# Post-norm squares added up elementwise before the sum over partitions, and a reordered opening

## The diff under test

For the four post-norms the squares of chunks 0 to 6 are added elementwise into one 128x544 tile, on VectorE in norm 1 and on GpSimd in norms 3, 5 and 7. TensorE sums that tile and the square of chunk 7 over partitions: two groups of 4 matmuls where there were eight. Norm 2 stays as it was. At the opening 9 filler matmuls stand ahead of the sample's transposes where 20 stood; VectorE scales the sample tile before it copies the sample's transposes, takes token tile 1 over from ScalarE, and takes tile 3 ahead of its last two scalings; PE's waits follow.

```diff
+        GATHERED = {1: sq_acc_first[:, :], 3: rows_in[:, 0:T], 5: sq_acc_late[:, :], 7: rows_in[:, 0:T]}
...
+        def gather_squares(eng, order, n, sq, ms):
+            for m in ms:
+                eng.wait_ge(sq_ready, squares_before(n) + m + 1)
+                if m > 1:
+                    eng.wait_ge(sq_gathered, gathered_before(n) + m - 1)
+                order(eng.tensor_tensor(GATHERED[n], GATHERED[n], sq[m % 2], ALU.add), sq_gathered)
...
+            def gathered_sum(n):
+                pe.wait_ge(sq_gathered, gathered_before(n) + DC - 2)
+                if n > 1:
+                    pe.wait_ge(root_ready, n - 1)
+                for q in range(4):
+                    ins = pe.matmul(b4[32 * q:32 * q + 32, 0:TQ], mean_d[:, :], GATHERED[n][:, q * TQ:(q + 1) * TQ], start=True, stop=False)
+                order(ins, sq_used)
...
# expanded_norms (norms 3 and 5)
-                stay_busy(3, idle)
+                gathered_sum(n)
+                stay_busy(2, idle)
                 square_sum(n, DC - 1, sq)
...
# opening, PE
-            stay_busy(20)
+            stay_busy(9)
...
-                stay_busy(6 if t == 1 else 2, b4)
+                stay_busy(4 if t == 1 else 2, b4)
...
-            pe.wait_ge(x_rooted, NT + 1)
+            pe.wait_ge(xt_ready, 2)
             turn_tokens(3)
-            stay_busy(4, b4)
+            stay_busy(8, b4)
...
# project_out, PE
-                        if 2 * i + j:
-                            square_sum(n, 2 * i + j - 1, sqm)
...
                 turn_pages(DB * NPG - 2)
+                gathered_sum(n)
                 square_sum(n, DC - 1, sqm)
...
# ffn, PE
-                        elif half:
-                            square_sum(n, 0, sqf)
...
-                            if half:
-                                pe.wait_ge(sq_ready, t * 2 + (squares_before(n) + m))
-                                for q in range(4):
-                                    ins = pe.matmul(b4[32 * q:32 * q + 32, 0:TQ], mean_d[:, :],
-                                                    sqf[(m - 1) % 2][:, q * TQ:(q + 1) * TQ], start=False, stop=False)
-                                ins.then_inc(sq_used, 1)
...
+                gathered_sum(n)
                 square_sum(n, DC - 1, sqf)
...
# square, ACT
+                if n in GATHERED:
+                    if m >= 3:
+                        act.wait_ge(sq_gathered, gathered_before(n) + m - 2)
+                    activate(sq[m % 2] if m else GATHERED[n], src, ACT.Square, sq_ready)
+                    return
...
# opening, ACT
-            take_tokens(1, 2)
+            take_tokens(2, 3)
             act.wait_ge(raw_ready[0], landed[0])
             weight_quarter(0, x_rooted)
-            take_tokens(2, 3)
...
# opening, DVE
-            dve.wait_ge(xt_turned, 1)
-            order(dve.tensor_copy(xT[:, :, 0:NS], b6[:, 0:DC * NS].rearrange("p (c t) -> p c t", c=DC)), xt_ready)
...
             for t in range(NT):
                 if t == 3:
                     dve.wait_ge(xt_turned, 4)
                     order(dve.tensor_copy(gains[:, :, :], b7[:, 0:DC * 8].rearrange("p (c t) -> p c t", c=DC)), gain_ready)
+                    take_tokens(3, 5)
                 scale_tile(t)
+                if t == 0:
+                    dve.wait_ge(xt_turned, 1)
+                    order(dve.tensor_copy(xT[:, :, 0:NS], b6[:, 0:DC * NS].rearrange("p (c t) -> p c t", c=DC)), xt_ready)
+                    take_tokens(1, 2)
...
# project_out of E_OUT, DVE, behind the split and ahead of the pairing
+                        gather_squares(dve, order, 1, sqm, ((), (1,), (2, 3), (4, 5))[i])
...
             project_out(E_OUT)
+            gather_squares(dve, order, 1, sqm, (DC - 2,))
...
# ffn and its callers, POOL
+                    gather_squares(pool, order, 5, sqm, range(1, DC - 1))
...
+            gather_squares(pool, order, 3, sqf, range(1, DC - 1))
...
+            gather_squares(pool, order, 7, sqf, range(1, DC - 1))
```

More of the change, by code:

```diff
@@ L258, in build_program @@
         sums_t = sb("sums_t", [P, 5, T], at=R0 + (DC + 2) * T * 4)
+        sq_acc_late = sb("sq_acc_late", [P, T], at=R0 + (DC + 7) * T * 4)
         class Expanded:
@@ L308, in build_program @@
         place["at"] = sin_at
+        sq_acc_first = sb("sq_acc_first", [P, T], at=sin_at)
         qds, inner_s = sb("qds", [P, RH, NS]), sb("inner_s", [NS, RH, NS])
@@ L412, in build_program @@
         h_hi, h_ready, ht_ready = sem("h_hi"), sem("h_ready"), sem("ht_ready")
-        sq_ready, sq_used = sem("sq_ready"), sem("sq_used")
+        sq_ready, sq_used, sq_gathered = sem("sq_ready"), sem("sq_used"), sem("sq_gathered")
         root_ready, rec_ready, rstd_ready = sem("root_ready"), sem("rec_ready"), sem("rstd_ready")
@@ L425, in build_program @@
         xs_ready, XS_AFTER = gain_ready, 1
-        sample_ev, SAMPLES_AFTER = xt_ready, 2
+        sample_ev, SAMPLES_AFTER = xt_ready, 3
         squared, SQUARES_AFTER = sem("swapped"), 2 * RH
@@ L508, in squares_before, with sums_before, sums_after, gathered_before @@
             return DC * SQUARED_NORMS.index(n)
+        GATHERED = {1: sq_acc_first[:, :], 3: rows_in[:, 0:T], 5: sq_acc_late[:, :], 7: rows_in[:, 0:T]}
+        def sums_before(n):
+            return sum(2 if m in GATHERED else DC for m in SQUARED_NORMS if m < n)
+        def sums_after(n):
+            return sums_before(n) + (2 if n in GATHERED else DC)
+        def gathered_before(n):
+            return (DC - 2) * sum(m < n for m in GATHERED)
+        def gather_squares(eng, order, n, sq, ms):
[4 more added lines that the diff above has]
+                order(eng.tensor_tensor(GATHERED[n], GATHERED[n], sq[m % 2], ALU.add), sq_gathered)
         def queries_of(t, j):
@@ L939, in _ @@
             pe.wait_ge(tile_in[4], 16)
-            pe.wait_ge(x_rooted, NT + 3)
+            pe.wait_ge(x_rooted, NT + 1)
             turn_tokens(4)
@@ L944, in _ @@
             turn_normal(1)
-            pe.wait_ge(xt_ready, 2)
-            pe.wait_ge(x_rooted, NT + 4)
+            pe.wait_ge(xt_ready, 3)
+            pe.wait_ge(x_rooted, NT + 3)
             meet(pe, order, 0)
@@ L1489, in square @@
             def square(n, m, src, sq):
-                if squares_before(n) + m >= 2:
-                    act.wait_ge(sq_used, squares_before(n) + m - 1)
+                if n in GATHERED:
[3 more added lines that the diff above has]
+                    return
+                if m >= 2:
+                    act.wait_ge(sq_used, sums_before(n) + m - 1)
                 activate(sq[m % 2], src, ACT.Square, sq_ready)
             def root(n):
-                act.wait_ge(sq_used, squares_before(n) + DC)
+                act.wait_ge(sq_used, sums_after(n))
                 if n > 1:
@@ L2024, in scale_tile, with take_tokens @@
                 order(dve.tensor_scalar(xn[0:rows, t, :], xin[0:rows, t, :], xrec[0:rows, t:t + 1], None, ALU.mult), x_scaled)
-            dve.wait_ge(xt_turned, 1)
-            order(dve.tensor_copy(xT[:, :, 0:NS], b6[:, 0:DC * NS].rearrange("p (c t) -> p c t", c=DC)), xt_ready)
+            def take_tokens(t, after):
+                dve.wait_ge(xt_turned, after)
+                for n in range(2):
+                    order(dve.tensor_copy(xT[:, 4 * n:4 * n + 4, NS + (t - 1) * P:NS + t * P], gemm[t % 2][:, n, :].rearrange("p (c t) -> p c t", c=4)),
+                          xt_ready if n else None)
             for t in range(NT):
@@ L2031, in _ @@
                     order(dve.tensor_copy(gains[:, :, :], b7[:, 0:DC * 8].rearrange("p (c t) -> p c t", c=DC)), gain_ready)
+                    take_tokens(3, 5)
                 scale_tile(t)
+                if t == 0:
+                    dve.wait_ge(xt_turned, 1)
+                    order(dve.tensor_copy(xT[:, :, 0:NS], b6[:, 0:DC * NS].rearrange("p (c t) -> p c t", c=DC)), xt_ready)
+                    take_tokens(1, 2)
             for k in range(DC):
                 if k < 3:
-                    dve.wait_ge(x_rooted, NT + (2, 5, 6)[k])
+                    dve.wait_ge(x_rooted, NT + (2, 4, 5)[k])
                     order(dve.tensor_tensor(wL[:, 0, 512 * k:512 * k + 512], raw[:, 0, 512 * k:512 * k + 512],
                                             wH[:, 0, 512 * k:512 * k + 512].bitcast(F32), ALU.subtract), x_scaled)
[L2038 to L2042, removed]
                 elif k == 3:
@@ L2711 @@
 PHI_LOADS = 16 * 4
-X_ROOTED, X_SCALED = NT + 6, NT + 3
+X_ROOTED, X_SCALED = NT + 5, NT + 3
 E_LOADS = 16 * 15
```

## The program it belongs to

```
xp = xp + rms_norm(mp, norm_mix_post[l])      # mp: the mixer's output
fp, cp = conv_ffn(rms_norm(xp, norm_ffn_pre[l]), ...)
xp = xp + rms_norm(fp, norm_ffn_post[l])
```

## Where the time went without the edit

| quantity | value |
|---|---|
| runs | 1598.75 us median |
| profiled execution, its own time | 1595.0 us |
| its span in the trace | 1593.3 us |
| PE busy | 1544.6 us (97%) |
| DVE / ACT / POOL busy | 826.9 (52%) / 682.7 (43%) / 231.0 us (14%) |
| PE on the chain that ended last | 89% |
| mean granted TensorE clock | 0.992 of full speed |
| one 128x544 add on DVE at 1545.35 us | 0.72 us |
| one 128x544 square on ACT at 1546.11 us | 0.66 us |

### One profiled run, no edit

One profiled execution on the slowest core, in us unless ns is written; L12 is line 12 of the kernel. 1 busy time (PEld: TensorE's weight loads), 2 busy tenths in 40 slices (PEclk: granted clock), 3 DMA queues, 4 the chain that ended last, 5 costly groups with the idle time before them and its releaser, 6 DMA issues.

```text
span 1593.3 us, 29797 instructions
## 1 busy us (share of the span) xinstructions
PE 1544.6 (97%) x12291; PEld 1387.9 (87%) x12291; DVE 826.9 (52%) x1323; ACT 682.7 (43%) x1289; POOL 231.0 (14%) x572
## 2 busy tenths in 40 slices
PE   8999999999999999998999999989989999999998
PEld 7799989699999999996777556668989999999997
DVE  4855452655531555558324666743585551355523
ACT  5222144455432545432423565664545542355522
POOL 3000000300000000002014344431020010000001
PEclk9999999999999999999999999999999999999999
DMA  7322337023233223322334420014213223332221
GB/s 233 101 82 83 97 79 194 19 80 88 81 96 97 80 79 86 81 89 80 115 108 92 166 74 1 1 61 93 72 49 84 79 78 99 88 98 79 72 80 56
DMA packets 180962, 138.32 MB, mean 87 GB/s; under 512 B 11600, under 2 KB 164464, under 8 KB 180800
## 3 DMA queue, kind: packets, MB, share of 16 engines
q1 hardware_dynamic: 173408, 115.36, 25.2%
q0 software_dynamic: 7456, 21.64, 4.7%
HBM read 128.14 MB, written 13.01 MB: 89 GB/s over the span
## 4 chain that ended last, share of the span: by engine, by line
PE 89%; DVE 6%; ACT 2%; issue 1%; POOL 1%; DMA 1%; POOLq 0%; SPq 0%; ACTq 0%; DVEq 0%
PE gemm L1163 43%; PE gemm L727 18%; PE gemm L738 9%; PE misc L696 6%; PE gemm L1303 2%; PE misc L1334 2%; PE misc L901 1%; DVE hL L1925 1%; PE gemm L901 1%; PE misc L774 1%; DVE y L1999 1%; DVE y L1985 1%; PE misc L1328 1%; PE misc L1011 0%; POOL pr L2691 0%
## 5 line engine op out<-in xcount | busy, mean ns | idle before, releaser
L1914 DVE TENSOR_TENSOR wL<-raw,wH 128x2048 fp32r<-128x2048 f32 (+1 forms) x106 | 219.7, 2072 | 151.1 <-ACT wH L1474 150.9
L1163 PE MATMUL gemm<-hH,wH 128*128 128x272 f32 x1280 | 268.5, 291 | 0.1
L1163 PE MATMUL gemm<-hH,wL 128*128 128x272 f32 x1280 | 264.9, 288 | 0.0
L1163 PE MATMUL gemm<-hL,wH 128*128 128x272 f32 x1280 | 264.0, 288 | 0.0
L1474 ACT ACTIVATE wH<-raw 128x2048 fp32r<-128x2048 f32 (+2 forms) x110 | 185.9, 1690 | 75.7 <-PE gemm L738 37.9
L1163 PEld LDWEIGHTS gemm<-hH,wH 128*128 128x128 f32 x1280 | 200.6, 188 | 5.9 <-issue 4.1
L1163 PEld LDWEIGHTS gemm<-hL,wH 128*128 128x128 f32 x1280 | 201.0, 188 | 0.0
L1163 PEld LDWEIGHTS gemm<-hH,wL 128*128 128x128 f32 x1280 | 199.9, 189 | 0.0
L2278 DVE SCALAR_TENSOR_TENSOR conv<-up,rows_t,conv 128x560 f32<-128x560 f32 x88 | 70.6, 802 | 207.8 <-ACT conv L1474 207.8
L1474 ACT ACTIVATE up<-gemm 128x32 f32<-128x32 f32 (+2 forms) x264 | 66.0, 324 | 174.9 <-PE gemm L1163 153.6
L727 PE MATMUL gemm<-hH,wH 128*128 128x272 f32 (+1 forms) x624 | 133.1, 295 | 0.8 <-issue 0.5
(11 more groups left out here) (426 smaller groups left out, 2670.6 us busy)
## 6 DMA issues: line engine op xcount, KB each, us to landing
raw<-in_f_w_in SPq DMA_DIRECT2D x88, 512.0 KB, 4.9
raw<-in_f_w_out SPq DMA_DIRECT2D x32, 704.0 KB, 4.6
raw<-in_e_w_in SPq DMA_DIRECT2D x12, 1024.0 KB, 5.1
raw<-in_o_w_in SPq DMA_DIRECT2D x10, 1024.0 KB, 5.0
raw<-in_e_w_out SPq DMA_DIRECT2D x4, 1024.0 KB, 6.1
raw<-in_o_w_out SPq DMA_DIRECT2D x16, 256.0 KB, 5.8
pages<-in_cache_cmp POOLq DMA_DIRECT2D x10, 256.0 KB, 4.0
xin<-in_x_prompt SPq DMA_DIRECT2D x4, 512.0 KB, 5.3
```

The lines of the kernel that those rows point to most:

```text
L1163: ins = pe.matmul(gemm[odd][:, n, 0:TH], w, x[:, k, n * TH:(n + 1) * TH], start=(k == 0 and part == 0), stop=(k == nk - 1 and part == 2))
L1914: order(dve.tensor_tensor(unit_view(wL, u), unit_view(raw, u), unit_view(wH, u).bitcast(F32), ALU.subtract), lo_ready)
```

## Forecast, written ahead of the run

The prediction took TensorE to bound the touched stages almost without a gap. Its terms, 8.0 + 4.0 + 1.0 + 2.5 = 15.5 us off, led from 1598.75 to 1583.2 us, range 1579.5 to 1588.5 us.

## Measured

The edit saved 0.56% of the run time.

The changed kernel takes 1590.84 us (median of 5 runs, 1588.18 to 1591.57) beside 1599.66 us before (5 runs): ratio 0.9944, 95% interval 0.9929 to 0.9958, so about 9 us faster. The forecast was 15.5 us off with a range of 1579.5 to 1588.5 us: the direction was right, the size was not.

A forecast was written before the change was run, and what follows sets the result against it.

The forecast's parts named there:

- main term: Norms 3, 5 and 7: TensorE bounds these stages, so removed sums are time; 8.0 us for norms 3 and 7, about 4.0 for 5.
- First step that failed: Norms 3, 5 and 7: seven sums vanish in each norm, 7 x 0.57 = 4.0 us gained per norm.
- Second step: Norm 1: VectorE's adds cost 1.4 us, TensorE's six missing sums come in about 2.5 us earlier; priced at 1 us gain.
- Third step: Opening: the first products can start at most about 3.5 us earlier; 2.5 us taken as gain.
- The way to slower that the forecast named: Lower opening clock, VectorE's adds delaying norm 1's loads, GpSimd slowing VectorE's splits: 15.5 us returned, near 1602 us; chance 0.02.

## Review

### Why the forecast was right in its main term and 6.5 us too hopeful

**The main cause of the gain.** In the three norms 3, 5 and 7 each sum of a square over partitions cost TensorE 0.37 us and slowed the products around it, together 0.57 to 0.59 us, and TensorE sets the end in these stages. The forecast said so, and the runs agree: the last six chunks of an MLP took 53.03 us with a sum ahead of each and 49.53 without, in every trace with the change. The attention mixer's norm gives the same: from its first product to the scaling behind the norm 59.7 us before and 56.2 after. Three norms at 3.5 us are 10.5 us. With these three alone, norm 1 and the opening put back as they were, the kernel took 1584.7 us beside 1600.5 before (ratio 0.9913, 0.9884 to 0.9941), 9.4 to 18.6 us less, which holds 10.5 us. That GpSimd's adds would hide was right: 1.37 us each in norms 3 and 7 and 1.47 in norm 5 at the median, and no product waited.

**First step that failed: seven sums counted, six on the path.** The forecast took 7 x 0.57 = 4.0 us for each of three norms. One of the seven stood behind the last product, where the chain waits for VectorE and ScalarE; the time from the last product to the scaling behind the norm is 6.8 us before and 6.7 after. Six sums are 3.5 us: 1.5 us too much over three norms.

**Second step: norm 1 priced as a gain of 1 us; it is a loss of 1.6 to 3.2 us.** The forecast set 1.4 us for VectorE's adds against 2.5 us for TensorE's missing sums. The sums were on the chain of the kernel before, which runs through TensorE up to 263.5 us. Behind them, though, stands a ring, which bounds the stage almost as tightly: VectorE pairs a page, TensorE transposes it, ScalarE copies it out and then splits the next weights, VectorE splits their low half and pairs the next pages, and the next page load waits for that pairing. The adds (0.72 us, then twice 1.5) were put into this ring, ahead of the pairings. The stretch from the projection's second chunk to norm 1's reciprocal was 60.5 us before, 62.1 to 63.7 us in four traces with the adds ahead of the pairings, 60.6 and 60.8 with norm 1 undone, and 59.9 us with the same adds moved behind the pairings. So the missing sums, with the adds out of the way, were worth 0.6 us and not 2.5, and the adds ahead of the pairings cost 2.2 to 2.5 us and not 1.4: together 1.6 to 1.9 us lost. The rest came in two of the four traces, where one chunk of 48 products took 7.5 us in place of 6.0. In the profiled run of the changed kernel the granted clock there is 0.78 on average, so part of the chunk ran at the lower of the two levels, 1.2 and 2.4 GHz. TensorE had waited 1.9 us for pairs just before, but so it had in the two traces in which the same chunk took 6.0 us; what brings the lower level is not shown.

**Third step: the opening priced as a gain of 2.5 us; its first product moved by +1.3 us in the profiled run and by -1.0 us in another.** The forecast saw that the scaling waited behind a long filler, and took the filler for waste. But in these traces the filler covered TensorE's slow start. With 20 filler matmuls ahead, the transposes ran at the full rate in all three traces (8 of 128x128 in 1.09 us). With 9, they ran at the full rate in two traces of five and at half in three (1.97 us): the unedited changed kernel started its first product at 21.25 us in one and at 19.00 us in the other, so the rate is worth 2.25 us. The old opening gave 19.2 to 20.2 us. The other half of the miss is order: VectorE copies a transposed tile ahead of the last two scalings, on which the first product waits. With that copy behind the scalings the first product started at 17.14 us, 1.86 us earlier than with it ahead, both with the transposes at the full rate; 0.32 us of it is that the transposes began earlier in that run, so the order is worth about 1.5 us. With the opening put back alone the kernel took 1586.8 us and the changed one on the same chip 1587.8 (ratios 0.9926 and 0.9931, intervals of 0.4%): on average the new opening is worth nothing that these runs can show.

That TensorE begins at the lower of its two levels, and that it leaves it after a time that varies, is what the durations show (the column of the granted clock does not): the first fillers took 441 ns each in all of five traces, against 275 ns for the same matmul at 7.5 to 9.5 us in the second trace of the changed kernel, and the full rate came before 6.9 us in one run and after 9.9 us in another of the same program. The Trainium skill, "TensorE: Matmul & The Clock Gate", Part 1, says that the engine is at half clock by default until activity releases it, and that how many early matmuls run slow differs from run to run; the traces agree, with 21.25 and 19.00 us.

**The sum.** 10.5, less 1.6 to 1.9 for norm 1's ring, and between -1.3 and +1.0 for the opening, is 7.3 to 9.9 us; measured are 9.0 us (0.56% of 1599.66), interval 6.7 to 11.4. A slow chunk in norm 1, where it falls, takes another 1.5 us. Against the forecast's 15.5 the three steps miss 1.5 us, 2.6 to 2.9 and 1.5 to 3.8. The way to slower that the forecast named did begin (lower rate at the opening, VectorE's adds holding back page loads), at 2.9 to 4.5 us of its 15.5; the part about GpSimd slowing VectorE's splits did not happen (2.07 us on average before and after). Its end near 1602 us was mis-added: 15.5 us returned are 1598.7. On another chip the runs with the adds behind the pairings and with norm 1 undone gained more than their parts add up to (at least 12.2 and 10.9 us against 9.4 and 9.3); that is not explained. Open stays how often the opening and norm 1 fall into the slow form: two or three traces of each form are no rate.

### What to carry to other kernels

Work taken off the engine that sets the end is time only where its next instruction would otherwise start at once; count the removals between products and leave out the one behind the last. Before moving work to an engine with idle time, ask whether that engine stands in a ring with loads and other engines at that place, and put the new work behind what the others wait for. A filler ahead of real work may be covering the slow start of TensorE: compare the durations of the first real instructions before and after cutting it.

### What the runs showed that I had not expected

The column of the granted clock stands at 1.00 for the first 10 us in both profiles, while the transposes there ran at half rate in one (8 of 128x128 in 1.97 us against 1.04 later). At the start, durations of one shape are the better clock.

A wait of 1.9 us of TensorE for pairs was followed, in two of four traces, by a chunk at 7.5 us in place of 6.0, and in the other two by none. Such chunks stand where nothing was edited, too: one of 48 products took 7.6 us in every one of the eight traces, at 139 to 162 us, here in the chains of the kernel before and after:

```profile
140.89 7.64 PE gemm L727 x48
```

```profile
161.74 7.66 PE gemm L752 x48
```

The granted clock is 0.78 in both, and in the 3.9 us and 5.7 us ahead TensorE was busy without a break. A slow chunk in one trace is thus no proof of a wait's cost.
